# Other memory layouts for the one-hot arrays and the matmul outputs of a sparse expert stage

## The chip, the cores and the metric

The kernel runs on one core of a Trainium2 chip. The metric is the device time of one execution in microseconds (us). The tensor engine (TensorE, PE in the profile) multiplies, the vector engine (VectorE, DVE) and the scalar engine (ScalarE, ACT) work on elements, GpSimd (POOL) helps, and SyncE (SP) issues the loads. A matmul's result goes to PSUM, which has 8 banks of 512 fp32 per partition; all else is in SBUF.

## The reference, cut to what matters

Two transformer blocks run over 256 tokens of width 1024. The change touches only the last part of the second, a feed-forward layer that picks 16 experts per head and token out of 16384 (8 heads, so 128 picks per token):

```python
def peer_ffn(x, w_q, sub_keys, u, v):
    ...
        expert = jnp.take_along_axis(cand_i, best_pos, axis=-1)
        gate = jax.nn.softmax(best_s, axis=-1)
        act = jax.nn.gelu(jnp.einsum('thkd,td->thk', u[expert], xb).astype(jnp.float32),
                          approximate=False)
        return jnp.einsum('thk,thkd->td', (gate * act).astype(v.dtype), v[expert])
```

An expert's number is `i * 128 + j`, with i and j from 0 to 127.

## The kernel before, in words

The kernel does not gather experts. It computes the activation of every expert for every token, multiplies it by a gate that is zero where the expert was not picked, and multiplies by all rows of v. The weights come as 650 tiles of 128 x 1024 fp32. SyncE loads a tile (L158), ScalarE rounds it to a high part (L173), VectorE (L185) or, in this stage for every third tile, GpSimd (L197) makes the low part, and TensorE takes both. A product is three matmuls (L235 to L237): high by high, high by low, low by high. All queues are written out by hand, as one list of steps per engine; there is a step for each tile.

The stage has three stretches. First come 16 tiles of `peer_q`, and then 128 tiles of `peer_u`, one for each j: 24 matmuls of 256 columns each, whose result, after Gelu, goes to `active[i, j, t]` with i on the partitions. Then come 128 tiles of `peer_v`, with matmuls of 512 columns. Beside the first two, VectorE finds the best experts. For each token t and each of its 128 picks (on the partitions) `picked` then holds i, j and the gate in three bf16 parts (`PARTS = 3`).

The gates of all (i, j) of four tokens (`LOT = 4`, so 64 lots) are made in one lot, one lot per step beside the later tiles of `peer_u`:

- `hots(q)` on VectorE makes `j_hot` (L2749) and `i_hot` (L2752), 128 numbers by 4 tokens, one where the number is the pick's. It then multiplies `j_hot` by the three gate parts to `j_gates` (L2756). These arrays are bf16. `i_hot` is stored as (i, token): neighbouring i are 4 elements, 8 bytes, apart. `j_hot` and `j_gates` are stored in pairs of tokens, (pair, j, 2 tokens): neighbouring j are 2 elements, 4 bytes, apart. The multiplication is one instruction for each of the two pairs.
- `lot(q)` on TensorE, a step later, takes a bank and runs 12 matmuls (4 tokens by 3 parts, L2517) with `i_hot` as weights and `j_gates` as the moving operand of 128 columns. The bank's 512 fp32 are stored as (token, j), so a matmul writes 128 neighbouring fp32.
- `weigh(q)` on VectorE (L2765) multiplies what `active` has already (j below n) by the bank; `weigh_pair(g)` (L2774) does so later for activations that came after the gates. `keep(q)` on ScalarE (L2614) copies the rest of the bank into `active`, after `weigh`, and frees the bank. Both go through the bank in the order (j, token).

A lot of q waits for `i_hot_made` and `hot_made` of q. `hots(q)` waits for the lot two before it, as `onehot` has two halves.

Two other places with reads at a wide step: in `tensor_inverses`, L913 and L923 take `straight[low, :, q]` and `turned[up, :, q]` as moving operands, fp32 whose columns are 32 elements apart, and L929 takes the dense `X5[up, q, :]`.

Of the kernel before, what the change touches and what calls it, by code (L numbers as in the profile page):

```python
# [13 lines left out]
ACT = mybir.ActivationFunctionType  # L14
AX = mybir.AxisListType

P = 128
# [14 lines left out]
KEYS = 128  # L32
# [89 lines left out]
def across(ap, n):  # L122
    return ap.unsqueeze(1).to_broadcast([P, n, ap.shape[1]])
# [89 lines left out]
def bank(k, name, emptied, key):  # L213

    b = k.bank_order[k.bank_turn % len(k.bank_order)]
    k.bank_turn += 1
    if k.bank_emptied[b]:
        before, at = k.bank_emptied[b]
        k.tensor.wait_ge(*before.at(at))
    k.bank_emptied[b] = (emptied, key)  # L220
    k.bank_of[name] = b
    return k.psum[:, b, :]
# [6 lines left out]
def result(k, name):  # L229

    return k.psum[:, k.bank_of.get(name, 0), :]
# [2173 lines left out]
SETS, PAIRS, LOT = 2 * PH, KEYS // 2, 4  # L2405

PARTS = 3
# [4 lines left out]
def peer_rooms(k):  # L2412
    r = k.room["peer"]
    active, picked, onehot = r["active"], r["picked"], r["onehot"]
    unit = lambda n: active[:, 8 * n:8 * n + 8, :].rearrange("p j t -> p (j t)")
    r.update(unit=unit, whole=fm(unit(0)), xn=tm(unit(1)), keys=unit(7).rearrange("p (s k) -> p s k", k=KEYS),
             qT=active[:, 8 * 8:8 * 10, :], score=[unit(12 + tb).rearrange("p (s k) -> p s k", k=KEYS) for tb in range(TB)],
             numbers=r["numbers"][:, :].rearrange("p (k t) -> p k t", t=LOT))
    r["pick"] = [peer_pick(unit(14 + tb), unit(10 + tb)) for tb in range(TB)]
    r["i_of"] = lambda q: picked[:, 0, lot_of(q)]  # L2420
    r["j_of"] = lambda q: picked[:, 1, lot_of(q)]
    r["gates_of"] = lambda q: picked[:, 2:2 + PARTS, lot_of(q)]
    width = LOT * KEYS
    r["i_hot"] = lambda q: onehot[:, q % 2, 0, :].rearrange("p (i t) -> p i t", t=LOT)

    r["j_gates"] = lambda q: onehot[:, q % 2, 1:1 + PARTS, :].rearrange("p w x -> p (w x)").rearrange(
        "p (s w j t) -> p s w j t", s=LOT // 2, w=PARTS, t=2)
    r["j_hot"] = r["j_hot"][:, :].rearrange("p (s j t) -> p s j t", s=LOT // 2, t=2)
    r["iota"] = k.small[:, P:2 * P]
    return r  # L2430

# [44 lines left out]
def active_by(q):  # L2476
    return (weighed_at(q) - 2 * PH) // 2 * 2
# [7 lines left out]
def tensor_peer(k):  # L2485
    tensor, r = k.tensor, k.room["peer"]
    use_banks(k, range(8))
    tensor_norm(k, "peer", r["xn"])
    ready = h_by_feature(k, "peer")
    base = FIRST["peer_q"][0]  # L2490

    def scores(h):
        ps = bank(k, ("expert_scores", h), k.expert_scores_out, h)
        tensor.wait_ge(*k.features_out.at(("peer_q", h)))
        if h == 0:
            tensor.wait_ge(*k.loaded["sub_keys"].at("sub_keys"))
        for tb in range(TB):
            for s in range(2):
                ins = tensor.matmul(ps[:, (2 * tb + s) * KEYS:(2 * tb + s + 1) * KEYS], r["qT"][:, 2 * h + s, block(tb)],
                                    r["keys"][:, 2 * h + s, :], start=True, stop=True)  # L2500
        ins.then_inc(*k.expert_scores_done.mark(h))

    def turn_picks(tb):
        ps = bank(k, ("picks", tb), k.picked_made, tb)
        w = r["pick"][tb]
        tensor.wait_ge(*k.picks_made.at(("gate", tb)))
        for i, src in enumerate((w["gate_flat"], w["chosen"][0], w["chosen"][1])):
            ins = tensor.transpose(ps[:, i * P:(i + 1) * P], src, k.ident)
        ins.then_inc(*k.picks_turned.mark(tb))

    def lot(q):
        ps = bank(k, ("lot", q), k.weights_kept, q).rearrange("p (t j) -> p t j", t=LOT)
        tensor.wait_ge(*k.i_hot_made.at(q))
        tensor.wait_ge(*k.hot_made.at(q))
        for n in range(LOT):
            for w in range(PARTS):
                ins = tensor.matmul(ps[:, n, :], r["i_hot"](q)[:, :, n], r["j_gates"](q)[:, n // 2, w, :, n % 2], start=(w == 0),  # L2517
                                    stop=(w == PARTS - 1))
        ins.then_inc(*k.lots_done.mark(q))

    def beside(step):
        h, when = divmod(step - SCORES_AT, 3)
        if 0 <= h < PH and when == 0:
            scores(h)
        for tb in range(TB):
            if step == PICKS_AT + PICK_STEPS * tb + PICK_STEPS - 2:
                turn_picks(tb)
        if 0 <= step - FIRST_WEIGHED - 2 < LOTS:
            lot(step - FIRST_WEIGHED - 2)

    def chunks_passed(c, ins):
        if c in (1, 3, 5):
            ins.then_inc(*k.bank_summed.mark(("chunks", c // 2)))
    step = 0
    for g in range(PH):
        ps = bank(k, ("peer_q", g), k.features_out, ("peer_q", g))
        for i in range(2):
            feature_major(k, ps[:, i * T:(i + 1) * T], k.hT, ready if step == 0 else None)
            beside(step)
            step += 1  # L2540
    for g in range(PAIRS):
        ps = bank(k, ("peer_u", g), k.weighed if waiting(g) else k.activated, ("pair", g))
        for i in range(2):
            feature_major(k, ps[:, i * T:(i + 1) * T], k.hT, passed=chunks_passed if (g, i) == (PAIRS - 1, 1) else None)
            beside(step)
            step += 1
    for tb in range(TB):
        for half in range(2):
            bank(k, ("values", tb, half), k.x_updated, ("peer", tb, half))
    for pair in range(PAIRS):  # L2550
        for i in range(2):
            n, w = take(k)
            if i == 0:
                tensor.wait_ge(*k.part_low_made.at(pair))
            for tb in range(TB):
                still = part(k.hT, EVERY, 2 * (pair % 3) + i, block(tb))
                for half in range(2):
                    ins = products(k, result(k, ("values", tb, half)), still, part(w, EVERY, half_of(half)),
                                   pair == 0 and i == 0, pair == PAIRS - 1 and i == 1)
                    if pair == PAIRS - 1 and i == 1 and (tb, half) != (1, 1):  # L2560
                        ins.then_inc(*k.bank_summed.mark(("peer", tb, half)))
            ins.then_inc(*k.tile_used.mark(n))


def scalar_peer(k):
# [45 lines left out]
    def keep(q):  # L2611

        scalar.wait_ge(*k.weighed.at(q))
        scalar.activation(r["active"][:, active_by(q):KEYS, lot_of(q)], result(k, ("lot", q)).rearrange(  # L2614
            "p (t j) -> p j t", t=LOT)[:, active_by(q):KEYS, :], ACT.Copy).then_inc(*k.weights_kept.mark(q))

    def part_high(pair):
        if pair >= 3:
# [25 lines left out]
def vector_peer(k):  # L2644
# [97 lines left out]
    def hots(q):  # L2742

        i_hot, j_hot, j_gates = r["i_hot"](q), r["j_hot"], r["j_gates"](q)
        vector.wait_ge(*(k.hot_made.at(q - 1) if q else k.picked_made.at(1)))
        if q >= 2:
            vector.wait_ge(*k.lots_done.at(q - 2))
        pairs, shape = LOT // 2, [P, LOT // 2, KEYS, 2]
        vector.tensor_tensor(j_hot, r["numbers"][:, :, 0:2].unsqueeze(1).to_broadcast(shape),  # L2749
                             r["j_of"](q).rearrange("p (s t) -> p s t", t=2).unsqueeze(2).to_broadcast(shape),  # L2750
                             ALU.is_equal).then_inc(*k.hot_steps.mark())
        vector.tensor_tensor(i_hot, r["numbers"], across(r["i_of"](q), KEYS), ALU.is_equal).then_inc(*k.i_hot_made.mark(q))  # L2752
        vector.wait_ge(*k.hot_steps.now())
        shape = [P, PARTS, KEYS, 2]
        for s in range(pairs):
            ins = vector.tensor_tensor(j_gates[:, s], j_hot[:, s].unsqueeze(1).to_broadcast(shape),  # L2756
                                       r["gates_of"](q)[:, :, 2 * s:2 * s + 2].unsqueeze(2).to_broadcast(shape), ALU.mult)
        ins.then_inc(*k.hot_made.mark(q))

    def weigh(q):  # L2760
        n = active_by(q)
        a = r["active"][:, 0:n, lot_of(q)]
        vector.wait_ge(*k.lots_done.at(q))
        vector.wait_ge(*k.activated.at(("pair", n // 2 - 1)))
        vector.tensor_tensor(a, result(k, ("lot", q)).rearrange("p (t j) -> p j t", t=LOT)[:, 0:n, :], a, ALU.mult).then_inc(  # L2765
            *k.weighed.mark(q))

    def weigh_pair(g):
# [444 lines left out]
```

## Time and profile before

| | us |
|---|---|
| median of 3 runs | 2292.65 |
| lowest and highest of them | 2288.61, 2298.92 |
| the profiled execution (the lowest of the three) | 2288.61 |
| its span, first to last instruction | 2287.3 |
| TensorE busy | 2161.5 |
| VectorE busy | 1576.3 |
| ScalarE busy | 1119.0 |
| GpSimd busy | 354.0 |

The 1.3 us between the span and the time lie outside the instructions. The mean granted clock of TensorE over the span is 0.953. Busy time is the sum of what an engine worked; TensorE's matmuls are pipelined, so the duration of one is longer than the time until the next one starts. The chain of waits follows the work that ended last back from the end, and gives each piece the time that it held the end.

### The profile page before, as it was taken

The page shows a single profiled execution, that of the slowest core. Times are in us where ns is not written, and L with a number is a line of the kernel's source. Part 1 is how long each engine was busy: PE and PEld are TensorE (multiplying, and loading weights), DVE is VectorE, ACT ScalarE, POOL GpSimd, SP SyncE. Part 2 cuts the span into 40 slices and gives each one's busy share as a digit, 9 for nine tenths or more (in the row PEclk, how much of TensorE's full clock was granted, in tenths as well). Part 3 has the DMA queues.
Part 4 walks back from the last instruction along what each step waited for, and adds up shares of the span by engine and source line. Part 5 has one row for each costly group of instructions (what it writes and reads, how often), then busy time and mean ns, then how long its engine had stood idle before and what let it go on. Part 6 is the DMA issues. An engine that isn't in the chain of part 4 may idle for free.

```text
span 2287.3 us, 33768 instructions
## 1 busy us (share of the span) xinstructions
PE 2161.5 (94%) x13268; PEld 1888.5 (83%) x13268; DVE 1576.3 (69%) x2595; ACT 1119.0 (49%) x1767; POOL 354.0 (15%) x166
## 2 busy tenths in 40 slices
PE   8997988899999999789999878899999999999999
PEld 6886768888888888568888667898999999888887
DVE  5667784466676766767666685589998996555554
ACT  5554542145554555546555684444444444444443
POOL 0000102200001000100003111223222222222222
PEclk9998996799999999879999998999999999999999
DMA  5665131036655666315665323444444444555554
GB/s 196 190 188 176 65 113 54 1 120 192 186 165 167 195 191 192 109 56 179 189 191 197 120 83 111 158 162 167 161 157 143 144 139 172 193 195 193 193 194 157
DMA packets 96652, 352.04 MB, mean 154 GB/s; under 512 B 10880, under 2 KB 11776, under 8 KB 96048
## 3 DMA queue, kind: packets, MB, share of 16 engines
q1 hardware_dynamic: 96496, 349.90, 46.7%
q8 instruction: 106, 1.74, 0.3%
q14 instruction: 50, 0.41, 0.1%
HBM read 348.81 MB, written 1.05 MB: 153 GB/s over the span
## 4 chain that ended last, share of the span: by engine, by line
PE 81%; DVE 13%; ACT 4%; issue 1%; POOL 1%; DMA 0%; SPq 0%; ACTq 0%; DVEq 0%
PE psum L235 17%; PE psum L237 16%; PE psum L236 16%; PE psum L279 14%; PE psum L278 6%; DVE tile_low L185 3%; PE psum L2517 2%; PE psum L995 2%; ACT tile_high L173 1%; PE psum L282 1%; POOL small L1596 1%; PE psum L321 1%; PE psum L759 1%; PE psum L1756 1%; PE psum L1740 1%
## 5 line engine op out<-in xcount | busy, mean ns | idle before, releaser
L185 DVE TENSOR_TENSOR tile_low<-raw_tiles,tile_high 128x1024 fp32r<-128x1024 f32 x543 | 677.0, 1249 | 370.5 <-ACT tile_high L173 364.0
L173 ACT ACTIVATE tile_high<-raw_tiles 128x1024 fp32r<-128x1024 f32 x650 | 686.3, 1056 | 465.4 <-PE psum L237 464.9
L279 PE MATMUL psum<-hT,tile_high 128*128 128x512 f32 x1408 | 494.0, 395 | 5.9 <-DVE tile_low L185 5.9
L197 POOL TENSOR_TENSOR tile_low<-raw_tiles,tile_high 128x1024 fp32r<-128x1024 f32 x107 | 270.9, 2531 | 761.1 <-ACT tile_high L173 761.1
L235 PE MATMUL psum<-hT,tile_high 128*128 128x256 f32 x1280 | 373.4, 292 | 8.5 <-DVE tile_low L185 3.9
L236 PE MATMUL psum<-hT,tile_high 128*128 128x256 f32 x1280 | 366.0, 286 | 0.0
L237 PE MATMUL psum<-hT,tile_low 128*128 128x256 f32 x1280 | 365.6, 286 | 0.0
L235 PE MATMUL psum<-tile_high,hT 128*128 128x512 f32 (+1 forms) x848 | 336.9, 397 | 17.8 <-DVE mix_arena L2333 9.3
L278 PE MATMUL psum<-hT,tile_low 128*128 128x256 f32 x1232 | 343.9, 279 | 0.0
L237 PE MATMUL psum<-tile_high,hT 128*128 128x512 f32 (+1 forms) x848 | 333.1, 393 | 0.0
L236 PE MATMUL psum<-tile_low,hT 128*128 128x512 f32 (+1 forms) x848 | 332.9, 393 | 0.0
L279 PEld LDWEIGHTS psum<-hT,tile_high 128*128 128x128 f32 x1408 | 258.5, 188 | 55.5 <-issue 6.6
L235 PEld LDWEIGHTS psum<-hT,tile_high 128*128 128x128 f32 x1280 | 249.5, 195 | 10.5 <-issue 8.0
L236 PEld LDWEIGHTS psum<-hT,tile_high 128*128 128x128 f32 x1280 | 249.7, 195 | 0.0
L237 PEld LDWEIGHTS psum<-hT,tile_low 128*128 128x128 f32 x1280 | 249.3, 195 | 0.0
L278 PEld LDWEIGHTS psum<-hT,tile_low 128*128 128x128 f32 x1232 | 232.5, 189 | 8.9
L235 PEld LDWEIGHTS psum<-tile_high,hT 128*128 128x128 f32 x848 | 162.6, 192 | 57.3 <-issue 10.9
L237 PEld LDWEIGHTS psum<-tile_high,hT 128*128 128x128 f32 x848 | 161.9, 191 | 33.9
L236 PEld LDWEIGHTS psum<-tile_low,hT 128*128 128x128 f32 x848 | 162.7, 192 | 32.8
L235 PE MATMUL psum<-tile_high,ffn_hidden_high 128*128 128x512 f32 x352 | 139.3, 396 | 2.5 <-DVE ffn_hidden_low L640 2.5
L236 PE MATMUL psum<-tile_low,ffn_hidden_high 128*128 128x512 f32 x352 | 139.0, 395 | 0.0
L237 PE MATMUL psum<-tile_high,ffn_hidden_low 128*128 128x512 f32 x352 | 139.0, 395 | 0.0
(335 smaller groups left out, 2631.7 us busy)
## 6 DMA issues: line engine op xcount, KB each, us to landing
raw_tiles<-ffn_in_dram SPq DMA_DIRECT2D x176, 512.0 KB, 3.6
raw_tiles<-peer_u_dram SPq DMA_DIRECT2D x128, 512.0 KB, 3.2
raw_tiles<-peer_v_dram SPq DMA_DIRECT2D x128, 512.0 KB, 3.7
raw_tiles<-ffn_out_dram SPq DMA_DIRECT2D x88, 512.0 KB, 3.5
raw_tiles<-w_kv_dram SPq DMA_DIRECT2D x16, 512.0 KB, 3.3
raw_tiles<-in_gates_dram SPq DMA_DIRECT2D x16, 512.0 KB, 3.2
raw_tiles<-peer_q_dram SPq DMA_DIRECT2D x16, 512.0 KB, 3.2
raw_tiles<-w_k_dram SPq DMA_DIRECT2D x8, 512.0 KB, 4.1
```

The source lines that it names most:

```text
L173: scalar.activation(k.high[:, n % SLOTS, :], k.raw[:, n % RAW_SLOTS, :], ACT.Copy).then_inc(*k.tile_high_made.mark(n))
L185: vector.tensor_tensor(k.low[:, n % SLOTS, :], k.raw[:, n % RAW_SLOTS, :], k.high[:, n % SLOTS, :].bitcast(F32), ALU.subtract).then_inc(*k ...
L197: pool.tensor_tensor(k.low[:, n % SLOTS, :], k.raw[:, n % RAW_SLOTS, :], k.high[:, n % SLOTS, :].bitcast(F32), ALU.subtract).then_inc(*k.p ...
L235: k.tensor.matmul(out, still[0], moving[0], start=first, stop=False)
L236: k.tensor.matmul(out, still[0], moving[1], start=False, stop=False)
L237: return k.tensor.matmul(out, still[1], moving[0], start=False, stop=last)
L278: k.tensor.matmul(ps[:, 0:T], low[:, c, :], both[:, c, 0, :], start=False, stop=False, skip_group_check=True)
L279: ins = k.tensor.matmul(ps, high[:, c, :], both[:, c, :, :], start=(c == 0), stop=(c == KC - 1), skip_group_check=True)
L282: k.tensor.matmul(ps[:, 0:T], low[:, c, :], both[:, c, 0, :], start=False, stop=False, skip_group_check=True)
L321: ins = k.tensor.transpose(ps[:, c * P:(c + 1) * P], src[:, c * P:(c + 1) * P], k.ident)
L995: ins = tensor.matmul(ps[:, i * HD:(i + 1) * HD], lhs, rhs, start=(j == 0), stop=(j == len(todo) - 1))
L2517: ins = tensor.matmul(ps[:, n, :], r["i_hot"](q)[:, :, n], r["j_gates"](q)[:, n // 2, w, :, n % 2], start=(w == 0), stop=(w == PARTS - 1))
```

## The change

Every lot's arrays are stored with the four tokens innermost. The bank of a lot is (j, token) instead of (token, j), so a matmul writes fp32 that are 4 elements (16 bytes) apart, and `weigh` and `keep` read it in the order in which it is stored. `j_hot` and `j_gates` are (j, token), as `i_hot` is already, so the moving operand's columns are 4 bf16 (8 bytes) apart instead of 2. `j_hot` is made in the form of `i_hot`, and the two multiplications to `j_gates` become one.

```diff
@@ peer_rooms
-    r["j_gates"] = lambda q: onehot[:, q % 2, 1:1 + PARTS, :].rearrange("p w x -> p (w x)").rearrange(
-        "p (s w j t) -> p s w j t", s=LOT // 2, w=PARTS, t=2)
-    r["j_hot"] = r["j_hot"][:, :].rearrange("p (s j t) -> p s j t", s=LOT // 2, t=2)
+    r["j_gates"] = lambda q: onehot[:, q % 2, 1:1 + PARTS, :].rearrange("p w (j t) -> p w j t", t=LOT)
+    r["j_hot"] = r["j_hot"][:, :].rearrange("p (j t) -> p j t", t=LOT)
@@ tensor_peer, lot
-        ps = bank(k, ("lot", q), k.weights_kept, q).rearrange("p (t j) -> p t j", t=LOT)
+        ps = bank(k, ("lot", q), k.weights_kept, q).rearrange("p (j t) -> p j t", t=LOT)
...
-                ins = tensor.matmul(ps[:, n, :], r["i_hot"](q)[:, :, n], r["j_gates"](q)[:, n // 2, w, :, n % 2], start=(w == 0),
+                ins = tensor.matmul(ps[:, :, n], r["i_hot"](q)[:, :, n], r["j_gates"](q)[:, w, :, n], start=(w == 0),
@@ scalar_peer, keep
         scalar.activation(r["active"][:, active_by(q):KEYS, lot_of(q)], result(k, ("lot", q)).rearrange(
-            "p (t j) -> p j t", t=LOT)[:, active_by(q):KEYS, :], ACT.Copy).then_inc(*k.weights_kept.mark(q))
+            "p (j t) -> p j t", t=LOT)[:, active_by(q):KEYS, :], ACT.Copy).then_inc(*k.weights_kept.mark(q))
@@ vector_peer, hots
-        pairs, shape = LOT // 2, [P, LOT // 2, KEYS, 2]
-        vector.tensor_tensor(j_hot, r["numbers"][:, :, 0:2].unsqueeze(1).to_broadcast(shape),
-                             r["j_of"](q).rearrange("p (s t) -> p s t", t=2).unsqueeze(2).to_broadcast(shape),
-                             ALU.is_equal).then_inc(*k.hot_steps.mark())
+        vector.tensor_tensor(j_hot, r["numbers"], across(r["j_of"](q), KEYS), ALU.is_equal).then_inc(*k.hot_steps.mark())
...
-        shape = [P, PARTS, KEYS, 2]
-        for s in range(pairs):
-            ins = vector.tensor_tensor(j_gates[:, s], j_hot[:, s].unsqueeze(1).to_broadcast(shape),
-                                       r["gates_of"](q)[:, :, 2 * s:2 * s + 2].unsqueeze(2).to_broadcast(shape), ALU.mult)
-        ins.then_inc(*k.hot_made.mark(q))
+        vector.tensor_tensor(j_gates, j_hot.unsqueeze(1).to_broadcast([P, PARTS, KEYS, LOT]),
+                             r["gates_of"](q).unsqueeze(2).to_broadcast([P, PARTS, KEYS, LOT]), ALU.mult).then_inc(
+                                 *k.hot_made.mark(q))
@@ vector_peer, weigh
-        vector.tensor_tensor(a, result(k, ("lot", q)).rearrange("p (t j) -> p j t", t=LOT)[:, 0:n, :], a, ALU.mult).then_inc(
+        vector.tensor_tensor(a, result(k, ("lot", q)).rearrange("p (j t) -> p j t", t=LOT)[:, 0:n, :], a, ALU.mult).then_inc(
```

## Rows read from the trace of the kernel before

**Rows 1.** The page: span, then each engine's busy time, share and instructions.

```profile
span 2287.3 us, 33768 instructions
PE 2161.5 (94%) x13268; PEld 1888.5 (83%) x13268; DVE 1576.3 (69%) x2595; ACT 1119.0 (49%) x1767; POOL 354.0 (15%) x166
```

**Rows 2.** The view of line L2517: durations in ns (least/median/most), first and last start (us).

```profile
L2517 PEld LDWEIGHTS psum<-peer_onehot x768: 111/113/137, 1668.9 to 1900.3; 128*128 128x128 bf16 x192
L2517 PE MATMUL psum<-peer_onehot x768: 218/221/249, 1668.9 to 1900.3; 128*128 128x128 bf16 x192
```

**Rows 3.** Busy time of each engine by stretch; columns named in the first line.

```profile
core 0: us, PE busy (x) PEld busy (x) DVE busy (x) ACT busy (x) POOL busy (x), PEclk, DMA share, GB/s
1663.00:1906.00 243.00, 243.00 (x2378) 240.25 (x2377) 227.71 (x399) 105.57 (x196) 59.17 (x22) 1.00 0.43 147
```

**Rows 4.** The chain of waits in 1738 to 1746 us: start, us held, what.

```profile
by line: PE psum L235 28.2%; PE psum L236 26.9%; PE psum L237 26.8%; PE psum L2517 19.9%
...
1738.63 0.75 PE psum L2517 x12
...
1742.29 0.74 PE psum L2517 x12
```

**Rows 5.** TensorE in order of time (start us, us), matmuls of 256 and 512 columns.

```profile
1909.80 0.28 PE L235 MATMUL psum<-hT,tile_high 128*128 128x256 f32 x1
...
1912.44 0.28 PE L236 MATMUL psum<-hT,tile_high 128*128 128x256 f32 x1
...
1999.70 0.39 PE L236 MATMUL psum<-tile_low,hT 128*128 128x512 f32 x1
...
2002.42 0.39 PE L236 MATMUL psum<-tile_low,hT 128*128 128x512 f32 x1
```

**Rows 6.** TensorE in order of time, 373 to 397 us, the small fp32 matmuls.

```profile
373.75 6.63 PE L913 MATMUL psum<-rwkv_spare,rwkv_arena 32*32 32x32 f32 x125
...
380.21 0.23 PE L913 MATMUL psum<-rwkv_spare,rwkv_arena 32*32 32x32 f32 x1
...
383.47 0.24 PE L929 MATMUL psum<-rwkv_spare,rwkv_arena 32*32 32x32 f32 x1
...
383.58 1.67 PE L929 MATMUL psum<-rwkv_spare,rwkv_arena 32*32 32x32 f32 x26
```

**Rows 7.** VectorE in order of time around one lot, 1736 to 1748 us.

```profile
1737.79 0.42 DVE L2749 TENSOR_TENSOR peer_j_hot<-peer_numbers,peer_picked 128x512 bf16<-128x512 bf16 x1
1738.12 0.42 DVE L2752 TENSOR_TENSOR peer_onehot<-peer_numbers,peer_picked 128x512 bf16<-128x512 bf16 x1
1738.45 1.02 DVE L2756 TENSOR_TENSOR peer_onehot<-peer_j_hot,peer_picked 128x768 bf16<-128x768 bf16 x2
1739.39 0.32 DVE L2774 TENSOR_TENSOR peer_active<-psum,peer_active 128x152 f32<-128x152 f32 x1
```

**Rows 8.** VectorE's waits, 1663 to 1906 us: us in total, times, longest.

```profile
DVE tile_low L185 <- ACT tile_high L173: 14.1, 17, 1.9
```

**Rows 9.** Groups by form, 1663 to 1906 us: busy us, mean ns, idle before.

```profile
L2765 DVE TENSOR_TENSOR peer_active<-psum,peer_active 128x456 f32<-128x456 f32 x2 | 1.2, 622 | 0.0
L2765 DVE TENSOR_TENSOR peer_active<-psum,peer_active 128x216 f32<-128x216 f32 x2 | 0.7, 372 | 0.0
...
L2774 DVE TENSOR_TENSOR peer_active<-psum,peer_active 128x456 f32<-128x456 f32 x1 | 0.6, 627 | 0.0
...
L2614 ACT ACTIVATE peer_active<-psum 128x296 f32<-128x296 f32 x2 | 0.8, 418 | 1.8 <-DVE peer_active L2765 1.8
...
L2608 ACT ACTIVATE peer_active<-psum 128x312 f32<-128x312 f32 x1 | 0.4, 428 | 0.0
```

**Rows 10.** The views of lines L2749, L2752 and L2756, as in rows 2.

```profile
L2749 DVE TENSOR_TENSOR peer_j_hot<-peer_numbers,peer_picked x64: 408/417/2478, 1663.7 to 1896.2; 128x512 bf16<-128x512 bf16 x64
...
L2752 DVE TENSOR_TENSOR peer_onehot<-peer_numbers,peer_picked x64: 409/417/430, 1664.1 to 1898.0; 128x512 bf16<-128x512 bf16 x64
...
L2756 DVE TENSOR_TENSOR peer_onehot<-peer_j_hot,peer_picked x128: 544/551/2768, 1664.4 to 1898.8; 128x768 bf16<-128x768 bf16 x128
```

## The prediction

> **What bounds the kernel now.** I read the profile's page first: TensorE is busy for 94% of the span, VectorE for 69% [rows 1]. The changed lines run only where the 64 lots are built and used. The view of line L2517 (the lots' matmuls) puts the first at 1668.9 us and the last at 1900.3 us [rows 2], so I cut the end of the kernel into stretches and asked for each engine's busy time. In 1663 to 1906 us TensorE is busy for 243.00 of 243 us, at a granted clock of 1.00, which is 2.4 GHz; VectorE is busy for 227.71 us of it [rows 3]. The reader is to see two things there. TensorE has no idle time at all, so anything that makes it shorter or longer passes straight into the span. VectorE has 243 - 227.71 = 15.3 us to spare: work taken from it is worth nothing here, and work given to it is free up to that sum. The chain of waits says the same: in 1738 to 1746 us it is TensorE lines alone, 19.9% of it the lots [rows 4].
>
> The next question is how fast the lots go. Twelve matmuls of a lot hold the chain for 0.75 and 0.74 us [rows 4], so 0.745 / 12 = 62.1 ns each. (Their own duration, 221 ns [rows 2], is pipelined and is not their price.) What does one column cost? Matmuls of 256 columns start 0.120 us apart (22 steps from 1909.80 to 1912.44), those of 512 columns 0.2267 us apart (12 steps from 1999.70 to 2002.42) [rows 5]. The difference, 106.7 ns for 256 columns, is 0.417 ns per column, one tick of 2.4 GHz. So a lot's matmul is 128 x 0.417 = 53.3 ns of columns and 8.8 ns besides: it runs at one column per tick, with a moving operand whose columns lie 4 bytes apart (two bf16) and an output that is dense.
>
> **The change, part by part.**
>
> *Output of the lots' matmuls.* Each wrote 128 neighbouring fp32; now it writes every fourth, 16 bytes apart. No matmul of this kernel writes PSUM with a gap, so no row has the price. Lower bound: nothing, as the 8.8 ns and the 53.3 ns are made of the instruction and its columns, and no row excludes that a gap is free.
>
> *Moving operand of the same matmuls.* Its columns lay 4 bytes apart, now 8. Here rows bound it. The weights of these matmuls (`i_hot`) already lie 8 bytes apart, 128 columns of them are loaded ahead of each of the 768 matmuls (LDWEIGHTS x768, median 113 ns), and matmul and load together still hold the 62.1 ns pace [rows 2, 4]: TensorE reads 128 columns at 8 bytes in 62 ns. And L913 reads a moving operand whose columns lie 128 bytes apart (32 fp32): 125 matmuls of 32 columns in 6.63 us, of which the last one's own 0.23 us is taken off, (6.63 - 0.23) / 124 = 51.6 ns each, while L929, whose moving operand is dense, needs (1.67 - 0.24) / 25 = 57.2 ns [rows 6]. Both are plain fp32 and slower per column than bf16, 51.6 / 32 = 1.61 ns, so they show only that a wide step costs no more than that. I take the read of 8 bytes at nothing, by the row of the weights, which has the same step and the same type.
>
> Upper bound for a column, whichever side is slow: 1.61 ns [rows 6], the slowest at which this trace shows one in such a run of matmuls. That is 128 x (1.61 - 0.417) = 153 ns more per matmul, and x768 = 117 us. Between 0 and 117 us I take two ticks per column for the write: the dense rows write one fp32 per tick, so one tick more is the smallest whole step by which a write with gaps can fall behind, and it is nearer to the rows at one tick than to those at four. This is a choice, not a measurement.
>
> The sum of it: 128 x 0.417 = 53.3 ns more per matmul, x768 = **41.0 us**. Nothing hides it, since TensorE has no gap in the stretch.
>
> The Trainium skill bears on both sides of this choice. The chapter "Advanced Engine Details and Errata", section "PSUM Cachelines", says that PSUM has lines of 8 bytes, that an access pattern with gaps slows matmuls significantly, and that pairs of neighbouring elements should stay together; no row of this trace shows it. An estimate from that page, with one fp32 per line where there were two, is a write at half the rate, which would give the same 41 us. The section "SBUF Cachelines" of the same chapter wants two hits on a 16-byte line; bf16 columns 8 bytes apart just have two, so by it the moving operand costs nothing, and the pace with weights at that step agrees.
>
> *VectorE, the one-hot arrays.* `j_hot` and `i_hot` have 512 bf16 each. `j_hot`'s innermost run grows from 2 to 4, the form that `i_hot` has now; they start 0.33 us apart either way (1737.79, 1738.12, 1738.45) [rows 7]. Nothing changes. The two multiplications of 768 elements become one of 1536. The pair takes 1739.39 - 1738.45 = 0.94 us, 0.47 each [rows 7]; the step from 512 elements (0.33) to 768 (0.47) is 0.547 ns per element, so one of 1536 takes 0.47 + 768 x 0.547 ns = 0.89 us. VectorE saves 0.05 us per lot, 3.2 us in all, and 64 instructions. It is hidden: it adds to the 15.3 us of idle time, which is waiting for ScalarE's tile copy (L173) [rows 3, 8]. If the cover were gone it would be worth those 3.2 us.
>
> *The two readers of a lot's bank.* `weigh` (VectorE) and `keep` (ScalarE) now read dense runs in place of elements 512 bytes apart. The wide step has cost nothing so far: 456 elements take 622 ns in `weigh` (L2765) and 627 ns in `weigh_pair` (L2774), which reads long dense runs; `keep` (L2614) takes 418 ns for 296, and the dense L2608, with another function, 428 ns for 312 [rows 9]. So there is nothing to gain.
>
> *Waits, queues and transfers.* No wait, bank or transfer is added or moved. `hots(q)` still ends a step before the lot that needs it. Where the lots get longer, the step (24 products and a lot, 1742.29 - 1738.63 = 3.66 us [rows 4]) grows to 3.66 + 0.64 = 4.30 us, so VectorE, ScalarE and the loads get more time per tile. Nothing new becomes late.
>
> **Sum.** Against the profiled execution's own 2288.61 us: + 41.0 - 0 - 0 = 2329.6 us. That execution is the fastest of the three; the median is 4.0 us above it, so set on the median the forecast is 2292.65 + 41.0 = **2333.6 us**, 1.8% slower. About 0.5% (11.5 us) is what a measurement of this kernel can tell from no change.
>
> **The rivals.**
> 1. *Both steps are free.* For it: the weights at 8 bytes and the readers at 512 bytes pay nothing for their steps [rows 2, 4, 9]. Against it: both are reads, and the write has no row. The time is 2292.65 - 0 = 2293 us, not slower. It decides as soon as a column costs less than 1.27 ticks (11.5 us / 41.0 us = 0.28).
> 2. *Three or four ticks per column.* Each fp32 then lands in a place of its own at the pace of L913 [rows 6]. Three ticks are 82 us: 2375 us; the bound of 1.61 ns is 117 us: 2410 us. For it: a step of 16 bytes is the whole lot's width, so no neighbour is ever written together. Against it: it needs more than one lost tick per element.
> 3. *A part of a tick* (1.1 to 1.6 ticks per column), if the slow writes are buffered or hide behind the 8.8 ns: 4 to 25 us, 2297 to 2318 us.
> 4. *VectorE becomes the bound.* The merged multiplication (outputs with a third dimension over innermost runs of 4) might run one element at a time. `weigh` shows that rate: (622 - 372) / 240 = 1.04 ns per element [rows 9]. Then 1536 elements take some 1.63 us against 0.94, 0.69 more, 44 us in all; 15.3 us of it is covered [rows 3], 29 us is not: 2322 us. Against it: the form of `i_hot`, 417 ns for 512 elements, already has the run of 4 under a broadcast, and is as fast as `j_hot` with its run of 2 (median 417 ns both [rows 10]).
> 5. *Faster by over 0.5%.* It would need 11.5 us. Even if all of the 8.8 ns per matmul went (6.8 us) it would not be enough, and VectorE's 3.2 us are off the chain: together they are 10.0 us.
>
> **How the numbers follow.** Two ticks 0.47; free 0.26; three or four ticks 0.14; part of a tick 0.08; VectorE bound 0.03; faster 0.02. The likeliest gives 2333.6 us, its own range is 2318 to 2348 us (1.6 to 2.35 ticks). The free case holds a fourth of the chance, so the range must reach down to it: 2288 to 2350 us leaves out only rival 2 and the faster case, 0.16. Faster 0.02; same 0.26; slower 0.72.
>
> **What would show it.** In the profile after: in the chain, the twelve L2517 take 1.38 us instead of 0.745 (12 x 115.4 ns), so the share of the lots in the stretch rises from 20% to about 32%; TensorE stays busy throughout 1663 to about 1947 us; the group L2756 has 64 instructions of 1536 elements, of some 0.97 us (the 551 ns of one now [rows 10] + 768 x 0.547 ns), and `weigh` and `keep` last as before. Everything ahead of 1663 us and after the lots is unchanged. If the twelve still take 0.745 us, rival 1 is right; at 2.0 us or more, rival 2. If TensorE waits for VectorE at the lots, it is rival 4. The prediction goes wrong above all by the price of a written column, for which the trace has no row, and by the moving operand, if a read of 8 bytes costs more as moving data than as weights.

## The result and the profile after

The changed kernel takes 2333.19 us (median of 4 runs, 2329.09 to 2336.44) against 2293.07 us (median of 4 runs of before). The ratio is 1.0182, with a 95% interval of 1.016 to 1.0204: slower by 1.8%. It rests on more runs than these four (21 of the changed kernel, with a median of 2334.0 us), so it lies a little above the quotient of the two medians. The profiled execution took 2329.79 us, with a span of 2328.5 us.

The page of the changed kernel, against [rows 1]: TensorE has the same number of instructions and is busy 41.3 us longer, which is the whole growth of the span (41.2 us). VectorE has 64 instructions less and is not busy for less.

```profile
span 2328.5 us, 33704 instructions
...
PE 2202.8 (95%) x13268; PEld 1928.7 (83%) x13268; DVE 1579.1 (68%) x2531; ACT 1123.0 (48%) x1767; POOL 348.5 (15%) x166
```

By stretch, in the columns of [rows 3], the changed kernel first up to the lots, then with them, then after them:

```profile
1500.00:1663.00 163.00, 154.63 (x1249) 153.70 (x1248) 143.98 (x358) 74.80 (x91) 46.98 (x17) 0.97 0.49 161
1663.00:1947.00 284.00, 284.00 (x2381) 280.45 (x2380) 232.31 (x337) 109.44 (x196) 54.67 (x23) 1.00 0.38 127
1947.00:2328.00 381.00, 377.77 (x1781) 317.34 (x1779) 194.07 (x165) 180.55 (x206) 109.42 (x46) 1.00 0.57 187
```

Before, the last of these lay at 1906 to 2287 us and was 381 us long too. The 41 us are all in the middle, which was 243 us long and now is 284, with TensorE busy throughout at the clock of before (1.00, 2.4 GHz).

The view of the lots' matmuls, now L2515, and the chain of waits in 1738 to 1750 us, which answer to [rows 2] and [rows 4]:

```profile
L2515 PEld LDWEIGHTS psum<-peer_onehot x768: 114/117/134, 1669.5 to 1941.4; 128*128 128x128 bf16 x192
L2515 PE MATMUL psum<-peer_onehot x768: 297/298/304, 1669.5 to 1941.5; 128*128 128x128 bf16 x192
```

```profile
by line: PE psum L2515 35.6%; PE psum L235 22.0%; PE psum L236 22.0%; PE psum L237 21.9%
...
1738.41 1.42 PE psum L2515 x12
...
1742.71 1.43 PE psum L2515 x12
```

The reader is to see the 1.42 where 0.745 stood. That is 118.5 ns per matmul in place of 62.1. The step from lot to lot is 1742.71 - 1738.41 = 4.30 us in place of 3.66, and 64 x 0.64 = 41 us. (Twelve times 56.4 ns is 0.68 us, of which 0.04 comes back: the first matmul behind a lot held the chain for 0.17 us and now for 0.12.)

VectorE in the changed kernel: the merged multiplication (least, median and most in ns), and a wait of `weigh` in 1663 to 1946 us (us in total, times, longest):

```profile
L2749 DVE TENSOR_TENSOR peer_onehot<-peer_j_hot,peer_picked x64: 942/948/952, 1665.0 to 1936.4; 128x1536 bf16<-128x1536 bf16 x64
```

```profile
DVE peer_active L2758 <- PE psum L2515: 9.3, 19, 0.9
```

The merged multiplication keeps the rate of the two that it replaces, 948 ns for 1536 elements against 551 ns for 768 [rows 10]; it doesn't fall to the 1.04 ns per element of rival 4. `i_hot` takes 415 ns (417 before). `weigh` (L2758) now waits for some lots, which it never did, but nothing waits for `weigh` on the chain. The readers did not change: 456 elements take 626 ns (622 in [rows 9]), and `keep` 418 ns for 296, as before:

```profile
L2758 DVE TENSOR_TENSOR peer_active<-psum,peer_active 128x456 f32<-128x456 f32 x2 | 1.3, 626 | 0.1
```

```profile
L2612 ACT ACTIVATE peer_active<-psum 128x296 f32<-128x296 f32 x2 | 0.8, 418 | 1.8 <-DVE peer_active L2758 1.8
```

### The profile page after: what moved, and what is told of

The parts are those of the page before. It is cut to its first block, busy times and chain, and to the rows that moved or that the text cites. A ratio compares the mean times of both kernels' runs of the same rounds, so it can differ in the third digit from the quotient of the medians.

```text
span 2328.5 us, 33704 instructions
## 1 busy us (share of the span) xinstructions
PE 2202.8 (95%) x13268; PEld 1928.7 (83%) x13268; DVE 1579.1 (68%) x2531; ACT 1123.0 (48%) x1767; POOL 348.5 (15%) x166
## 4 chain that ended last, share of the span: by engine, by line
PE 80%; DVE 14%; ACT 4%; issue 1%; POOL 1%; DMA 0%; SPq 0%; ACTq 0%; DVEq 0%
PE psum L235 16%; PE psum L237 16%; PE psum L236 16%; PE psum L279 14%; PE psum L278 6%; PE psum L2515 4%; DVE tile_low L185 3%; PE psum L995 2%; ACT tile_high L173 1%; PE psum L282 1%; POOL small L1596 1%; PE psum L321 1%; PE psum L759 1%; DVE peer_active L2710 1%; PE psum L1756 1%
## 5 line engine op out<-in xcount | busy, mean ns | idle before, releaser
L197 POOL TENSOR_TENSOR tile_low<-raw_tiles,tile_high 128x1024 fp32r<-128x1024 f32 x107 | 265.3, 2479 | 807.3 <-ACT tile_high L173 807.3
```

The source lines that it names most:

```text
L197: pool.tensor_tensor(k.low[:, n % SLOTS, :], k.raw[:, n % RAW_SLOTS, :], k.high[:, n % SLOTS, :].bitcast(F32), ALU.subtract).then_inc(*k.p ...
```

## The experiments

The profile after cannot say which of two edits doubled the time of a matmul: the write with gaps, as I had it, or the moving operand at 8 bytes, which I had set to nothing. The first two runs separate them. The first four kernels, each with four runs or more, are compared with the kernel before on the same chip, 2293.16 us (median of 13 runs). The others ran once each, with a profile; what they show rests on the chain and not on the time.

**The write alone.** In the kernel before:

```diff
-        ps = bank(k, ("lot", q), k.weights_kept, q).rearrange("p (t j) -> p t j", t=LOT)
+        ps = bank(k, ("lot", q), k.weights_kept, q).rearrange("p (j t) -> p j t", t=LOT)
...
-                ins = tensor.matmul(ps[:, n, :], r["i_hot"](q)[:, :, n], r["j_gates"](q)[:, n // 2, w, :, n % 2], start=(w == 0),
+                ins = tensor.matmul(ps[:, :, n], r["i_hot"](q)[:, :, n], r["j_gates"](q)[:, n // 2, w, :, n % 2], start=(w == 0),
```

and the same for the two readers.

> The kernel before with one part of the change alone: a lot's bank is (j, token), so the matmuls write fp32 16 bytes apart, and weigh and keep read it so. The moving operand stays at 4 bytes and VectorE's one-hot instructions stay as they were. Theory A (the write with gaps sets the price): the twelve matmuls hold the chain for 1.42 us as in the changed kernel, time 2329 to 2336 us, +40 us. Theory B (the moving operand at 8 bytes sets it): they stay at 0.745 us, time 2290 to 2296 us. Theory C (the two add up, as 118.5 ns is more than the 115.4 ns of two ticks per column): between, at about 1.38 us for the twelve and 2331 us.

Measured: 2330.8 us (2325.34 to 2333.81), ratio 1.0154 (1.0125 to 1.0184). The chain of this kernel:

```profile
1741.38 1.34 PE psum L2517 x12
```

So the write does cost, 111.7 ns per matmul: two ticks per column (106.7 ns) and 5 ns. In this trace the matmuls of a lot start 109 ns apart in the median (100 ns between the first two), those that begin a sum (`start=True`) and those that add to one alike, so it isn't the adding that costs.

**The read alone.** In the changed kernel the bank is put back:

```diff
-        ps = bank(k, ("lot", q), k.weights_kept, q).rearrange("p (j t) -> p j t", t=LOT)
+        ps = bank(k, ("lot", q), k.weights_kept, q).rearrange("p (t j) -> p t j", t=LOT)
...
-                ins = tensor.matmul(ps[:, :, n], r["i_hot"](q)[:, :, n], r["j_gates"](q)[:, w, :, n], start=(w == 0),
+                ins = tensor.matmul(ps[:, n, :], r["i_hot"](q)[:, :, n], r["j_gates"](q)[:, w, :, n], start=(w == 0),
```

> The changed kernel with the bank put back to (token, j): the write is dense again, while the moving operand stays at 8 bytes and VectorE's two multiplications stay merged. Theory A: twelve matmuls in 0.745 us, time 2290 to 2296 us, no difference from before; VectorE's saving of some 0.05 us per lot buys nothing. Theory B: 1.42 us and 2333 us. Theory C: 0.745 us plus at most 12 x 3 ns = 0.04 us per lot, 2.4 us in all, 2295 us.

Measured: 2338.77 us (2334.3 to 2339.39), ratio 1.0191 (1.0164 to 1.0217). The chain of this kernel:

```profile
1738.44 1.42 PE psum L2515 x12
```

All three theories fall as they were put. The read alone costs as much as the whole change, 1.42 us per twelve, and the write alone nearly as much, 1.34 us. Together they cost 1.42 and not the sum, 0.745 + 0.595 + 0.675 = 2.02 us. So each side has its own rate, and the slower of them sets the pace of the matmul. Undoing the write alone gives nothing back; undoing the read alone gives back 0.08 us per lot, some 5 us of the 41.

**What makes a write slow.** Two banks in other orders, in the kernel before. First pairs of tokens, a step of 8 bytes:

```diff
-        ps = bank(k, ("lot", q), k.weights_kept, q).rearrange("p (t j) -> p t j", t=LOT)
+        ps = bank(k, ("lot", q), k.weights_kept, q).rearrange("p (s j t) -> p s j t", s=LOT // 2, t=2)
...
+                ins = tensor.matmul(ps[:, n // 2, :, n % 2], r["i_hot"](q)[:, :, n], r["j_gates"](q)[:, n // 2, w, :, n % 2], start=(w == 0),
```

> The kernel before with the bank stored in pairs of tokens: a matmul writes fp32 8 bytes apart, every second one. Theory A1 (any write without a neighbour beside it costs a second tick): 1.42 us per twelve, 2333 us, just as a step of 16 bytes. Theory A2 (the price grows with the step, because fewer of the written words fall in a wider unit than 8 bytes): less than 1.42 us, for instance 1.06 us at one and a half ticks, 2313 us.

Then runs of two neighbouring fp32, 32 bytes apart:

```diff
+        ps = bank(k, ("lot", q), k.weights_kept, q).rearrange("p (a t b) -> p a t b", t=LOT, b=2)
...
+                ins = tensor.matmul(ps[:, :, n, :], r["i_hot"](q)[:, :, n], r["j_gates"](q)[:, n // 2, w, :, n % 2].rearrange("p (a b) -> p a b", b=2), start=(w == 0),
```

> The kernel before with the bank stored as (j / 2, token, j mod 2): a matmul writes runs of two neighbouring fp32, the runs 32 bytes apart, so it has gaps but never a single fp32. Theory A1 (what costs is an fp32 without its neighbour): 0.745 us per twelve, 2290 to 2296 us, although the pattern has gaps. Theory A2 (any gap costs, or a wider unit than 8 bytes is filled): above 0.9 us, at one tick and a half per column 1.06 us and 2313 us, at two 1.42 us and 2333 us.

Measured: the step of 8 bytes 2331.25 us, ratio 1.0161 (1.0135 to 1.0187), and 1.34 us per twelve, exactly the step of 16 bytes. The runs of two: 2292.69 us (median of 10 runs), ratio 0.9999 (0.9986 to 1.0011), and 0.75 us. Their chains, in this order:

```profile
1741.06 1.34 PE psum L2517 x12
```

```profile
1741.25 0.75 PE psum L2517 x12
```

A1 holds in both. It isn't the gap that costs: it is an fp32 written without its neighbour. The Trainium skill says in "Advanced Engine Details and Errata", "PSUM Cachelines", that PSUM has lines of 8 bytes and that every two elements should be contiguous; the two runs agree with that. They disagree with its other sentence, that any non-contiguous pattern slows matmuls significantly: 0.9999 is the ratio of one with 64 runs.

**Is the write's price added or hidden?** In the kernel before, the fp32 matmuls of the expert scores write 16 bytes apart:

```diff
-                ins = tensor.matmul(ps[:, (2 * tb + s) * KEYS:(2 * tb + s + 1) * KEYS], r["qT"][:, 2 * h + s, block(tb)],
+                ins = tensor.matmul(ps.rearrange("p (k m) -> p m k", m=4)[:, 2 * tb + s, :], r["qT"][:, 2 * h + s, block(tb)],
```

> The kernel before, whose fp32 matmuls of the expert scores (64 instructions of 128 columns, eight of which hold the chain for 0.89 us before, 111 ns each) write their fp32 16 bytes apart, with ScalarE reading them so. Theory W1 (a written fp32 without its neighbour needs two ticks, beside the array's own work): hidden, because these matmuls need two ticks per column anyhow (106.7 of the 111 ns), 0.89 us per eight. Theory W2 (a gap doubles a matmul's time whatever its pace): 1.75 us per eight. The time of the whole does not tell them apart (0 against 7 us); the chain does.

Measured: 2297.52 us beside 2299.05 us, and eight of them hold the chain as long as before. The two chains, before and then this kernel:

```profile
1508.05 0.89 PE psum L2499 x8
```

```profile
1503.95 0.89 PE psum L2499 x8
```

W1 holds: where a column takes two ticks anyway (111 ns for 128), a write with gaps is free. These matmuls differ from the lots' in type as well as in pace, and no run separates the two. The fp32 matmuls of `peer_u`, which run at one tick per column [rows 5], have no run with such a write, so its price there is not shown.

**What makes a read slow.** Six kernels change only the view that the lots' matmuls take as moving operand (their output is then not the gates; the number and size of the instructions stay). All are the kernel before with `r["j_gates"](q)[:, n // 2, w, :, n % 2]` replaced; with the runs of two and four the output, still dense, is only written down in the same runs:

```diff
# neighbouring bf16
+ r["onehot"][:, q % 2, 1 + w, n * KEYS:(n + 1) * KEYS]
# 6 bytes apart
+ r["onehot"][:, q % 2, 1 + w, 0:3 * KEYS].rearrange("p (j t) -> p j t", t=3)[:, :, min(n, 2)]
# 16 bytes apart
+ r["onehot"][:, q % 2, 1 + min(w, 1):3 + min(w, 1), :].rearrange("p w (j t) -> p (w j) t", t=2 * LOT)[:, :, n]
# 32 bytes apart
+ r["onehot"][:, q % 2, :, :].rearrange("p w (j t) -> p (w j) t", t=16)[:, :, n]
# runs of two, 16 bytes apart
+ r["onehot"][:, q % 2, 1 + w, :].rearrange("p (a t b) -> p a t b", t=LOT, b=2)[:, :, n, :]
# runs of four, 32 bytes apart
+ r["onehot"][:, q % 2, 1 + w, :].rearrange("p (a t b) -> p a t b", t=LOT, b=4)[:, :, n, :]
```

The first three to be run:

> The kernel before, whose lots' matmuls take as moving operand 128 neighbouring bf16 (2 bytes apart) of the same array instead of the gates' 4-byte step; the lots' values are therefore not the gates. Theory R1 (a column costs one tick as long as two columns fall in a stretch of 8 bytes): 0.745 us per twelve, as before. Theory R2 (the price of a column grows smoothly with its step, and 4 bytes pay already): below 0.745 us, down to 12 x 53.3 = 0.64 us.

> The kernel before, whose lots' matmuls take a moving operand with columns 16 bytes apart (every eighth bf16, running on into the next part of the array), so the lots' values are not the gates; the write is dense. Theory R1: two ticks per column as at 8 bytes, since both have one column per 8 bytes: 1.42 us per twelve, 2333 us. Theory R2 (each doubling of the step halves the rate): four ticks, 12 x 222 = 2.7 us per twelve, 2290 + 64 x 1.95 = 2415 us.

> The kernel before, whose lots' matmuls take as moving operand runs of two neighbouring bf16, the runs 16 bytes apart, so the lots' values are not the gates; the write is dense. Theory R1 (two columns in a stretch of 8 bytes are enough): 0.745 us per twelve, 2290 to 2296 us. Theory R3 (all lines of 16 bytes passed over cost, two columns to a line being too few, as the 8-byte step suggests): 1.42 us per twelve and 2333 us.

They left R1 without support: 16 bytes cost twice the price of 8, and runs of two, though they have two columns in 8 bytes, cost as much as single ones 8 bytes apart. R3 got its 1.42 us. R2 got its 2.7, and at 2 bytes the saving that it had announced, though a small one (0.70). What all of them have in common is the number of 16-byte stretches that hold a wanted column. Theory R4 was formed from that, and the next runs were made to break it:

> The kernel before, whose lots' matmuls take a moving operand with columns 32 bytes apart (every sixteenth bf16), so the lots' values are not the gates; the write is dense. Theory R4 (each stretch of 16 bytes that holds a wanted column costs four ticks, however many columns it gives): one column per stretch at 16 bytes and at 32, so 2.77 us per twelve as at 16, about 2441 us. Theory R2 (each doubling of the step halves the rate: 62, 118, 231 ns so far): 5.4 us per twelve, 2610 us.

> The kernel before, whose lots' matmuls take a moving operand with columns 6 bytes apart (every third bf16), so the lots' values are not the gates; the write is dense. Theory R4: 128 columns lie in 48 stretches of 16 bytes, 48 x 4 = 192 ticks = 80 ns and 5 to 12 ns besides, 1.02 to 1.10 us per twelve, 2310 to 2316 us. Theory R5 (a threshold: two ticks per column from some step on, nothing in between): 0.745 or 1.42 us per twelve, 2293 or 2335 us.

> The kernel before, whose lots' matmuls take as moving operand runs of four neighbouring bf16 (8 bytes), the runs 32 bytes apart, so the lots' values are not the gates; the write is dense. Theory R4 (each 16-byte stretch that holds a wanted column costs four ticks): 32 such stretches, 128 ticks, which the array needs anyhow: 0.745 us per twelve, 2290 to 2299 us. Theory R6 (the whole distance passed over costs, wanted or not): 1024 bytes are passed as at the 8-byte step, so 1.42 us per twelve, 2335 us.

The chains of the six, in the order dense, 6, 16, 32 bytes, runs of two, runs of four:

```profile
1741.21 0.70 PE psum L2517 x12
```

```profile
1740.22 1.10 PE psum L2517 x12
```

```profile
1739.44 2.76 PE psum L2517 x12
```

```profile
1739.26 2.81 PE psum L2517 x12
```

```profile
1741.10 1.43 PE psum L2517 x12
```

```profile
1738.32 0.75 PE psum L2517 x12
```

| moving operand, 128 bf16 columns | 16-byte stretches with a column | at 4 ticks each | us per twelve | ns per matmul | time, us (before beside it) |
|---|---|---|---|---|---|
| dense | 16 | 27 ns (columns: 53) | 0.70 | 58 | 2290.53 (2296.07) |
| 4 bytes apart (before) | 32 | 53 ns | 0.745 | 62 | 2293.16 |
| runs of four, 32 bytes apart | 32 | 53 ns | 0.75 | 62 | 2299.33 (2293.60) |
| 6 bytes apart | 48 | 80 ns | 1.10 | 92 | 2316.58 (2299.05) |
| 8 bytes apart | 64 | 107 ns | 1.42 | 118 | 2338.77 (2293.16) |
| runs of two, 16 bytes apart | 64 | 107 ns | 1.43 | 119 | 2332.49 (2296.07) |
| 16 bytes apart | 128 | 213 ns | 2.76 | 230 | 2440.97 (2296.07) |
| 32 bytes apart | 128 | 213 ns | 2.81 | 234 | 2437.34 (2299.05) |

R4 survived all three: 16 and 32 bytes cost the same within 2%, 6 bytes lies between 4 and 8 where the count of stretches puts it, and runs of four are free although they pass over as much memory as single columns 8 bytes apart. A matmul takes one tick per column or four ticks per 16-byte stretch, whichever is more, and 5 to 21 ns besides. That the stretches are aligned lines is how I counted them; no run shifted their start. What makes up the 5 to 21 ns is open too: dense columns are 4 ns faster than those 4 bytes apart, though the rule gives both 53 ns.

Two things limit the table. In the kernels with 16 and 32 bytes the mean granted clock over the lots was 0.95, where the other read kernels had 1.00, so their times hold more than the reads' price: 768 times 168 ns is 129 us of the 145 us at 16 bytes. Their chains are from 1739 us, where the clock was 1.00. And the ticks are ticks of 2.4 GHz. At the lower clock there is only L913, whose 32 fp32 columns lie in 32 stretches. The same number of its matmuls, one every 57 ns, passed in 1.20 us of the kernel before at either level (stretch; busy us of PE and PEld for this line, with their instructions; granted clock):

```profile
374.10:375.30 1.20, 1.20 (x25) 1.20 (x23) 1.00 0.00 0
377.32:378.52 1.20, 1.20 (x25) 1.20 (x23) 0.50 0.00 0
```

Four ticks of 1.2 GHz for each of the 32 would be 107 ns. So at least for this fp32 read the price of a stretch did not double with the tick. Whether it is a fixed 1.67 ns no run decides.

**The weights.** The kernel before with `r["i_hot"](q)[:, :, n]` replaced by a view of step 16 bytes (again not the gates):

```diff
-                ins = tensor.matmul(ps[:, n, :], r["i_hot"](q)[:, :, n], r["j_gates"](q)[:, n // 2, w, :, n % 2], start=(w == 0),
+                ins = tensor.matmul(ps[:, n, :], r["onehot"][:, q % 2, 0:2, :].rearrange("p w (j t) -> p (w j) t", t=2 * LOT)[:, :, n],
+                                    r["j_gates"](q)[:, n // 2, w, :, n % 2], start=(w == 0),
```

> The kernel before, whose lots' matmuls take their weights 16 bytes apart instead of 8 (every eighth bf16, running on into the next part of the array), so the lots' values are not the gates; moving operand and write as before. Theory L1 (weights are read by another path than the moving operand, so the step does not matter to them): 0.745 us per twelve, LDWEIGHTS 113 ns. Theory L2 (weights pay four ticks for each stretch of 16 bytes too, but the 8-byte step was hidden somehow): 2.7 us per twelve, 2415 us or more.

Measured: 2302.23 us beside 2299.05. The view of the line, and the chain:

```profile
L2517 PEld LDWEIGHTS psum<-peer_onehot x768: 141/144/169, 1678.1 to 1913.9; 128*128 128x128 bf16 x192
```

```profile
1737.98 0.81 PE psum L2517 x12
```

A step of 16 bytes costs weights 31 ns per load, of which some 5 ns per matmul reach the chain, where the same step costs a moving operand 168 ns. L2 is false; L1 is nearly right, as the step is not quite free.

## Why the prediction was right, and where it was wrong

The time (2333.6 us forecast, 2333.19 measured), the place and the absence of any other effect on the chain were right. One of the two causes was missed, and it happened to have nearly the size of the one that was named, so the closeness of the time is in part luck. The two ticks, too, were put down as a choice.

- *The write, two ticks per column.* Right. Alone it makes 1.34 us per twelve against 1.38 forecast, and the runs with 8 bytes and with runs of two show the reason.
- *The moving operand at 8 bytes, set to nothing.* Wrong. Alone it makes a matmul take 118.5 ns in place of 62.1, at least as much as the write does (111.7). The forecast got away with it because the two prices don't add. Had the change moved only the read, the same reasoning would have forecast no change, and the result was 1.9% slower.
- *The argument from the weights.* This is where that step failed. The row [rows 2] shows that TensorE loads weights 8 bytes apart at the pace of 62 ns, and I carried it over to the moving operand. The runs show that weights and moving operand have different prices for one and the same step: 5 and 168 ns at 16 bytes. The rule of the Trainium skill that I let agree with it ("SBUF Cachelines" in "Advanced Engine Details and Errata", two hits on a 16-byte line) is contradicted by the runs for the moving operand: two hits per line halve the rate (118 ns), and full rate for bf16 needs four (62 ns).
- *The upper bound of 1.61 ns per column from L913.* Badly made. It was read from matmuls of 32 columns of fp32, while fp32 instructions of 128 columns pass every 111 ns (0.89 us for eight), 0.87 ns per column: so the 51.6 ns of the small ones are no column price. It was also set beside a tick of 2.4 GHz although the granted clock was 0.50 for the second half of L913 and all of L929, and 51.6 is a mean that a few matmuls with nearly the same start pull down: the regular distance is 57 ns, that of the dense L929. The worst read measured here is 234 ns, 172 more than before, above the 153 ns that I called an upper bound.
- *VectorE.* Right. The merged multiplication took 948 ns (0.97 us forecast) and rival 4 is out. The 3.2 us of saving bought nothing, and its busy time in the page even rose by 2.8 us, as `j_hot` instructions were held for longer (their mean went from 836 to 1033 ns, with a median of 416). What holds them was not tried; nothing on the chain waited for them.
- *Readers, waits, the other stages.* Right on the chain, by the rows above: `weigh` and `keep` last as long as before, and TensorE has no wait in 1663 to 1946 us. "Nothing new becomes late" missed that `weigh` now waits for the lots 19 times, 9.3 us in all, off the chain.

Rival 1 (free) was the one that I held nearest, at 0.26. Its support was a read of another kind, and both edits had to be free for it.

## What to carry to other kernels

At the granted clock of 1.00, the matmuls of these runs go at the pace of the slowest of three things: the columns, the 16-byte stretches that the moving operand touches, and the words of the output. So pack the moving operand with at least four wanted bf16 columns in each 16 bytes, and let the output keep pairs of fp32 together; gaps beyond that cost no more than 4 ns per matmul here (58 ns dense, 62 with gaps). Don't read the price of one port from another: the weights of these very matmuls had the step that doubled the time of the moving operand. And when a change makes two edits to one instruction, test each alone before you undo one, as here either alone keeps nearly the whole loss.

## What the runs showed of the hardware that was not expected

- Reads of the moving operand: four ticks of 2.4 GHz per 16-byte stretch, where that is more than one per column. 58, 62, 92, 118, 230 and 234 ns for 128 bf16 columns at steps of 2, 4, 6, 8, 16 and 32 bytes.
- Writes: an fp32 without its neighbour takes two ticks, whether the step is 8 or 16 bytes (1.34 us per twelve both); runs of two, 32 bytes apart, are free (ratio 0.9999).
- The two prices overlap: 1.34 alone, 1.42 alone, 1.42 together. The write's also hides under the fp32 matmuls of the expert scores, at 0.89 us per eight with and without the gaps.
- The weights' step from 8 to 16 bytes lengthened a load from 113 to 144 ns and a matmul's pace from 62 to 68 ns.
- L913's fp32 matmuls, with 32 columns 128 bytes apart, started every 57 ns at the granted clock of 1.00 and of 0.50 alike.
